# Attention with two key tiles a round, four logit banks and four probability buffers

### What is the reference?

```python
logits = (jnp.einsum('bhqd,bhkd->bhqk', q[:, :, s0:s1], k[:, :, :s1]).astype(jnp.float32)
          + log_f_cum[:, :, s0:s1, None] - log_f_cum[:, :, None, :s1])
causal = jnp.arange(s0, s1)[:, None] >= jnp.arange(s1)[None, :]
p = jax.nn.softmax(jnp.where(causal, logits, -jnp.inf), axis=-1)
outs.append(jnp.einsum('bhqk,bhkd->bhqd', p.astype(v.dtype), v[:, :, :s1]))
...
return (o * jax.nn.silu(z)) @ w_out
```

### What was edited?

The steps go two to a round. In a round TensorE first makes the logits of both steps (with rough matmuls between them), then the value sums of the two steps of the round before. `logits` has four banks and `probs` four buffers. The two banks come from `total` and `top_turned`: the key sums are written over `o` of the same query block once the gate multiplication has read it, and the turned maxima go into a bank of `rough`. VectorE's order changes with it: the gate multiplication comes at the head of the round, the third and fourth rough maxima between additions, and the normalization later.

```diff
-        probs = st.sb("probs", [P, 3, 2, BLK])
+        probs = st.sb("probs", [P, 4, 2, BLK])
...
-        logits, rough = st.ps("logits", [P, 2, BLK]), st.ps("rough", [P, 2, BLK])
+        logits, rough = st.ps("logits", [P, 2, 2, BLK]), st.ps("rough", [P, 2, BLK])
         o = st.ps("o", [P, 2, BLK])
-        total, top_turned = st.ps("total", [P, BLK]), st.ps("top_turned", [P, BLK])
+        top_turned = rough[:, 0]
...
-            probs_ok.wait(pe, p, 2 * j + h - 2)
-            out = logits[:, h, off:BLK]
+            probs_ok.wait(pe, p, 2 * j + h - 4)
+            out = logits[:, j % 2, h, off:BLK]
...
             if kb == 0:
-                gated.wait(pe, p, m - 2)
+                logged.wait(pe, p, m - 2)
...
-            if m:
-                inv_ok.wait(pe, p, m - 1)
+            gated.wait(pe, p, m)
             for h in range(2):
-                ins = nc.tensor.matmul(total[h * DH:(h + 1) * DH], ones[:, :], sum_v[:, m % 2, h], start=True, stop=True)
+                ins = nc.tensor.matmul(o[h * DH:(h + 1) * DH, m % 2], ones[:, :], sum_v[:, m % 2, h], start=True, stop=True)
...
-                for j in range(STEPS + 3):
-
-                    roughs = list(max_steps(j)) if more else []
-                    for h in range(2):
-                        if j < STEPS:
-                            exact_logits(pe, p, j, h, s)
-                        for r in roughs[h:h + 1]:
-                            rough_logits(pe, p + 1, i + s, 1 - s, r)
-                    if 1 <= j <= STEPS:
-                        sum_values(pe, p, j - 1, s)
-                    for r in roughs[2:]:
-                        rough_logits(pe, p + 1, i + s, 1 - s, r)
+                for j in range(0, STEPS + 4, 2):
+
+                    roughs = list(max_steps(j)) + list(max_steps(j + 1)) if more else []
+                    if j < STEPS:
+                        for n in range(4):
+                            exact_logits(pe, p, j + n // 2, n % 2, s)
+                            for r in roughs[n:n + 1]:
+                                rough_logits(pe, p + 1, i + s, 1 - s, r)
+                    if 2 <= j < STEPS + 2:
+                        for done in (j - 2, j - 1):
+                            sum_values(pe, p, done, s)
+                    for r in roughs[4:]:
+                        rough_logits(pe, p + 1, i + s, 1 - s, r)
...
-                for j in range(STEPS + 5):
-                    roughs = list(max_steps(j)) if more else []
+                for j in range(0, STEPS + 6, 2):
+                    roughs = list(max_steps(j)) + list(max_steps(j + 1)) if more else []
+                    for m in late(j, 3):
+                        gate(p, i, s, m)
                     for r in roughs[:2]:
                         reduce(dve, p + 1, r)
-                    for h in range(2):
-                        if (j, h) in ON_DVE:
-                            add_up(p, j, h)
-                    for r in roughs[2:]:
-                        reduce(dve, p + 1, r)
+                    for n in range(4):
+                        if (j + n // 2, n % 2) in ON_DVE:
+                            add_up(p, j + n // 2, n % 2)
+                        for r in roughs[2 + n:3 + n] if n < 2 else ():
+                            reduce(dve, p + 1, r)
                     for m in late(j, 1):
                         if m < NB - 1:
                             join(p, m)
-                    for m in late(j, 2):
-                        gate(p, i, s, m)
-                    for m in late(j, 4):
+                    for r in roughs[4:]:
+                        reduce(dve, p + 1, r)
+                    for m in late(j, 5):
                         normalize(p, m)
...
-                            pv_ok.wait(act, p, j - 3)
-                            summed(p, j - 3, h)
-                            probs_ok.done(nc.scalar.activation(probs[:, j % 3, h, off:BLK], logits[:, h, off:BLK], ACT.Exp))
-                    for m in late(j, 3):
+                            pv_ok.wait(act, p, j - 4)
+                            summed(p, j - 4, h)
+                            probs_ok.done(nc.scalar.activation(probs[:, j % 4, h, off:BLK], logits[:, j % 2, h, off:BLK], ACT.Exp))
+                    for m in late(j, 4):
```

More of the change, by code:

```diff
@@ L1730, in attention @@
         ev = lambda n, per, credit=0: Event(st, n, per, credit)
-        logits_ok, probs_ok, pv_ok = ev("logits_ok", 2 * STEPS), ev("probs_ok", 2 * STEPS, 2), ev("pv_ok", STEPS, 3)
-        v_summed, g_summed = ev("v_summed", len(ON_DVE), 6), ev("g_summed", len(ON_POOL))
+        logits_ok, probs_ok, pv_ok = ev("logits_ok", 2 * STEPS), ev("probs_ok", 2 * STEPS, 4), ev("pv_ok", STEPS, 4)
+        v_summed, g_summed = ev("v_summed", len(ON_DVE), 8), ev("g_summed", len(ON_POOL))
         joined, total_ok = ev("joined", 2 * (NB - 1), 2), ev("total_ok", NB, 2)
-        logged, inv_ok = ev("logged", NB), ev("inv_ok", NB)
+        logged, inv_ok = ev("logged", NB, 2), ev("inv_ok", NB)
         rough_ok, reduced = ev("rough_ok", MAXS), ev("reduced", MAXS, 2)
@@ L1777, in _ @@
             pool.wait_ge(rows_set[1], 2)
-            for e in (probs_ok, pv_ok, v_summed, joined, total_ok, reduced, top_ok, minus_ok, gated, u_ok):
+            for e in (probs_ok, pv_ok, v_summed, joined, total_ok, reduced, top_ok, minus_ok, gated, u_ok, logged):
                 e.give_credit(pool)
@@ L1799, in body @@
                             probs_ok.wait(pool, p, 2 * j + h)
-                            x = probs[:, j % 3, h, off:BLK]
+                            x = probs[:, j % 4, h, off:BLK]
                             if kb == 1:
@@ L1875, in rough_bank @@
         def rough_bank(j, alone):
-            return (logits if alone and j % 4 >= 2 else rough)[:, j % 2]
+            return (logits[:, 0] if alone and j % 4 >= 2 else rough)[:, j % 2]
         def rough_logits(pe, p, i, s, j, alone=False):
@@ L1884, in rough_logits @@
             q_at = slice(qb * BLK + sub * P, qb * BLK + (sub + 1) * P)
+            if j == 0:
+                minus_ok.wait(pe, p, -1)
             reduced.wait(pe, p, max(j - 4, -2) if alone else j - 2)
@@ L1919, in exact_logits @@
             q_at, k_at = slice(qb * BLK + off, (qb + 1) * BLK), slice(kb * P, (kb + 1) * P)
-            probs_ok.wait(pe, p, 2 * j + h - 2)
-            out = logits[:, h, off:BLK]
+            probs_ok.wait(pe, p, 2 * j + h - 4)
+            out = logits[:, j % 2, h, off:BLK]
             nc.tensor.matmul(out, K1[s][0:DH + 3, h, k_at], Q1[s][0:DH + 3, h, q_at], start=True, stop=False)
             if kb >= qb * NQ:
-                nc.tensor.matmul(logits[:, h, off:off + P], ident_b[:, :], mask_k[:, :], start=False, stop=False)
+                nc.tensor.matmul(logits[:, j % 2, h, off:off + P], ident_b[:, :], mask_k[:, :], start=False, stop=False)
             logits_ok.done(nc.tensor.matmul(out, K2[s][:, h, k_at], Q2[s][:, h, q_at], start=False, stop=True))
@@ L1935, in sum_values @@
                 at = slice(h * DH, (h + 1) * DH)
-                ins = nc.tensor.matmul(o[at, m % 2, off:BLK], V[s][:, kb, at], probs[:, j % 3, h, off:BLK],
+                ins = nc.tensor.matmul(o[at, m % 2, off:BLK], V[s][:, kb, at], probs[:, j % 4, h, off:BLK],
                                        start=kb == 0, stop=kb == NQ * (qb + 1) - 1)
@@ L1976, in body @@
                         sum_tiles(pe, p, m)
-                    if more and j == MAX_END + 1:
+                    if more and j == MAX_END:
                         turn_top(pe, p + 1)
@@ L1994, in add_up @@
                 probs_ok.wait(dve, p, 2 * j + h)
-                x, to = probs[:, j % 3, h, off:BLK], sum_v[:, m % 2, h, off:BLK]
+                x, to = probs[:, j % 4, h, off:BLK], sum_v[:, m % 2, h, off:BLK]
                 if kb == 0:
@@ L2059, in body @@
                             logits_ok.wait(act, p, 2 * j + h)
-                            pv_ok.wait(act, p, j - 3)
-                            summed(p, j - 3, h)
-                            probs_ok.done(nc.scalar.activation(probs[:, j % 3, h, off:BLK], logits[:, h, off:BLK], ACT.Exp))
-                    for m in late(j, 3):
+                            pv_ok.wait(act, p, j - 4)
+                            summed(p, j - 4, h)
+                            probs_ok.done(nc.scalar.activation(probs[:, j % 4, h, off:BLK], logits[:, j % 2, h, off:BLK], ACT.Exp))
+                    for m in late(j, 4):
                         total_ok.wait(act, p, m)
                         u_ok.wait(act, p, m - 1)
-                        logged.done(nc.scalar.activation(inv[:, :], total[:, :], ACT.Ln))
+                        logged.done(nc.scalar.activation(inv[:, :], o[:, m % 2], ACT.Ln))
                         logged.wait(act, p, m)
```

### What did one profiled run look like?

How to read it: one execution, slowest core, us unless ns; L and a number is a source line. 1 busy time by engine, 2 the same in 40 slices (tenths; PEclk the granted TensorE clock), 3 DMA queues, 4 the chain that set the end, 5 groups by cost and what they waited for, 6 DMA issues and landing times. The chain is left out here.

```text
span 3595.3 us, 45723 instructions
## 1 busy us (share of the span) xinstructions
PE 3215.7 (89%) x15502; PEld 2319.9 (65%) x15502; DVE 1758.8 (49%) x2795; ACT 1233.5 (34%) x2112; POOL 674.8 (19%) x666
## 2 busy tenths in 40 slices
PE   4499999999968997969999699996999999899798
PEld 2277776888857885857888578873444445444476
DVE  3534454566635664544211332116776667666433
ACT  2435555444414553233111321210434444344411
POOL 1100000233235541110000000001333323333210
PEclk7799999999989998989999899995999999999899
DMA  9712122567655654554421434218223342330243
GB/s 394 274 39 68 50 71 60 178 208 209 190 151 191 208 173 158 175 175 143 117 75 36 136 111 117 95 47 191 63 71 95 93 107 54 80 80 13 99 135 117
DMA packets 279739, 453.50 MB, mean 126 GB/s; under 512 B 75600, under 2 KB 172560, under 8 KB 270240
## 3 DMA queue, kind: packets, MB, share of 16 engines
q1 hardware_dynamic: 237792, 340.55, 31.7%
q0 software_dynamic: 26144, 94.65, 8.4%
q10 hardware_dynamic: 15600, 15.73, 1.5%
HBM read 291.50 MB, written 159.22 MB: 125 GB/s over the span
## 5 line engine op out<-in xcount | busy, mean ns | idle before, releaser
L2062 ACT ACTIVATE at_probs<-at_logits 128x512 f32<-128x512 f32 (+3 forms) x640 | 334.4, 533 | 461.5 <-PE at_logits L1925 377.9
L309 PE MATMUL pa_y<-pa_h_high,pa_w_high 128*128 128x512 f32 x1056 | 428.7, 406 | 28.9 <-DVE pa_w_low L618 22.3
L1899 DVE TENSOR_REDUCE at_partial<-at_rough 128x1 f32<-128x512 f32 (+1 forms) x600 | 356.4, 608 | 177.9 <-PE at_rough L1890 108.4
L311 PE MATMUL pa_y<-pa_h_high,pa_w_low 128*128 128x512 f32 x1056 | 420.2, 398 | 0.0
L310 PE MATMUL pa_y<-pa_h_low,pa_w_high 128*128 128x512 f32 x1056 | 420.1, 398 | 0.0
L1807 POOL TENSOR_TENSOR at_sum_g<-at_sum_g,at_probs 128x512 f32<-128x512 f32 (+2 forms) x240 | 250.6, 1061 | 408.6 <-ACT at_probs L2062 407.0
L1936 PE MATMUL at_o<-at_probs,at_V 128*64 128x512 f32 (+3 forms) x1280 | 311.5, 565 | 3.5 <-ACT at_probs L2062 3.5
L1922 PE MATMUL at_logits<-at_Q,at_K 67*128 67x512 f32 (+3 forms) x640 | 272.5, 426 | 28.1 <-issue 13.1
L1887 PE MATMUL at_rough<-at_K,at_Q 66*128 66x512 f32 (+1 forms) x600 | 241.2, 408 | 50.0 <-DMA at_K<-s_Fp 47.5
L1925 PE MATMUL at_logits<-at_Q,at_K 128*128 128x512 f32 (+3 forms) x640 | 257.9, 403 | 0.0
L309 PEld LDWEIGHTS pa_y<-pa_h_high,pa_w_high 128*128 128x128 f32 x1056 | 200.0, 189 | 82.0 <-issue 27.8
(11 more groups left out here) (331 smaller groups left out, 5408.4 us busy)
## 6 DMA issues: line engine op xcount, KB each, us to landing
at_Q<-s_Q SPq DMA_DIRECT2D x96, 256.0 KB, 6.1
s_qkv<-pa_sil POOLq DMA_DIRECT2D x16, 1024.0 KB, 6.5
pa_sil<-s_qkv SPq DMA_DIRECT2D x16, 1024.0 KB, 6.9
dr_kv<-s_qkv SPq DMA_DIRECT2D x16, 1024.0 KB
s_K<-pk_parts SPq DMA_DIRECT2D x32, 512.0 KB, 8.0
s_Q<-pb_parts SPq DMA_DIRECT2D x32, 512.0 KB, 8.0
at_K<-s_K SPq DMA_DIRECT2D x32, 512.0 KB, 5.2
pa_wraw<-in_a_w_in_dram ACTq DMA_DIRECT2D x15, 1024.0 KB, 5.9
```

The lines of the kernel that those rows point to most:

```text
L309: nc.tensor.matmul(out, w_high[:, k], h_high[:, k], start=k == 0, stop=False)
L311: ins = nc.tensor.matmul(out, w_low[:, k], h_high[:, k], start=False, stop=k == KC - 1)
L1899: reduced.done(nc.vector.tensor_reduce(partial[:, h, qb * NQ + sub, grp:grp + 1], rough_bank(j, alone)[:, 0:width], AX.X, ALU.max))
L2062: probs_ok.done(nc.scalar.activation(probs[:, j % 3, h, off:BLK], logits[:, h, off:BLK], ACT.Exp))
```

### How long did it take before?

| | before |
|---|---|
| time, median of 3 runs | 3604.94 us (3596.3 to 3618.21) |
| profiled execution, its own time | 3596.84 us |
| span in the profile | 3595.3 us |
| TensorE matmuls busy in the span | 3215.7 us (89%) |
| 2620 to 2720 us (attention), busy of 100 us | TensorE 98.04, VectorE 76.33, ScalarE 43.11, GpSimd 35.58 |
| granted TensorE clock, 2620 to 2720 us | 0.99 |
| rough maxima (L1899), mean of one | 608 ns |
| exponential (L2062), mean of one | 533 ns |
| value sums (L1936), busy | 311.5 us in 1280 entries |
| TensorE waits, 2500 to 3300 us: for the next pair's gate rows (DMA) | 24.5 us, 4 times |
| the same, for probabilities before logits (L1922) | 6.3 us |
| the same, for the rough maxima (L1899) | 2.6 us |

### What was predicted before the run?

The prediction took TensorE to bound the attention stage. From 3605 us it subtracted 48 us for fewer passages and for banks and buffers, and added 14 us for key sums and next pair's rows: 3571 us, range 3545 to 3602.

### Did it help?

Run time stayed within half a per cent, down by 0.46%.

| | before | after |
|---|---|---|
| time, median (20 runs each) | 3604.6 us (3593.78 to 3623.47) | 3588.2 us (3579.03 to 3595.73) |
| ratio | | 0.9954, 95% interval 0.9942 to 0.9965 |
| span in the profile | 3595.3 us | 3583.7 us |
| VectorE's additions, mean of one | 606 ns (L2001) | 788 ns (L2003) |

The account below looks back on a forecast made before the run.

Parts of the forecast that it names:

- fewer passages between wide and 64-column matmuls: TensorE, attention: value sums of two steps side by side save 160 passages of 0.28 us, 45 us.
- the additional banks and buffers: Attention: four logit banks and four probability buffers take away TensorE's short waits for ScalarE and VectorE, 2 to 4 us.
- key sums wait for the gate multiplication: Ends of the eight pairs: key sums in the outputs' bank wait, about 1.2 us each with hand-over, 10 us lost.
- the wait for the next pair's rows: Attention: this 24.5 us wait ends with a transfer, so some 4 us of what is won is given back.
- TensorE sets the pace: Attention stage: TensorE is the bound, busy 98.04 of 100 us, against VectorE 76.33 and ScalarE 43.11.
- The waits for maxima: TensorE's short waits for VectorE, 2.6 us, counted within the 2 to 4 us gain from banks and buffers.
- what goes against it: Attention: losses from key sums waiting for the gate and from the next pair's rows, 14 us together.
- The prediction's rival: Attention: TensorE waits about 0.5 us for VectorE's maxima in each of 160 rounds, clock falls: about 3640 us; slower 0.11.

### Why was the prediction right or wrong?

The prediction said 3571 us: 45 us won by fewer passages between wide and 64-column matmuls, 2 to 4 us by the additional banks and buffers, 10 us lost at the ends of pairs, where key sums wait for the gate multiplication, and 4 us in the wait for the next pair's rows. Measured were 3588 us, 16 us less than before.

- **That TensorE sets the pace, and that the passages are what the change saves: right, and near in size.** With the value sums of the two steps put apart again and all else kept, the kernel took 3638 us, 50 us more than the changed one; in the trace the attention grew by 46.5 us (36.4 us from step 4 to the end of seven pairs, 6.6 us in the last pair, the rest at pairs' starts). That is 152 passages (there and back) at 0.31 us. Against the kernel before it is 146 passages (312 to 166), 45 us: the forecast had 160 at 0.28 us, so that its 45 us were met is partly luck. The Trainium skill, TensorEngine Tiling (Array Packing), section Key Properties, says that changing the tiling mode drains TensorE; the trace agrees that there is a price, about 0.3 us for the way there and back. The type of numbers changes at the same places, from f32r to f32, and no run here separates the two.
- **That more banks and buffers take waits from TensorE (2 to 4 us): the right way, and too small.** TensorE waited for probabilities for 6.3 us before logits and for 3.5 us before value sums, some 10 us in all; after the change neither wait is left. In the last pair, the changed kernel with the value sums apart takes 83.5 us where the kernel before takes 83.3 us, although its key sums come 2.2 us later. The waits for maxima, which the prediction counted with these, did not shrink but grew.
- **The failed step is the sum of what goes against it.** It had 14 us: 10 for the key sums and 4 for the next pair's rows. The rest of the change costs 34 to 35 us even after those 10 us won by the buffers: that is how much slower than before the changed kernel is with its value sums apart (3638 against 3603 us, 907.4 against 873.3 us in the trace's attention). The traces of the changed kernel and of the one before show these parts.
  - The key sums at a pair's end start 2.5 us after the last value sums, instead of 0.4 us: 8 x 2.1 = 17 us, not 10. The prediction counted the gate and a hand-over. It missed that the gate stands behind the normalization of the block before in VectorE's order, and that behind ScalarE's two activations.
  - TensorE waits for rough maxima 17.4 instead of 6.2 us, 11 us more, which had no term. The prediction's rival, a wait of half a microsecond for maxima in every round, had the right engine and the wrong place: it is some tenths in the few rounds at a block's end, where joins (1.28 us) and gate (0.68 us) stand ahead of the maxima. This place is read from the timelines; no run moved joins or gate. That the maxima are late through slower additions is ruled out: with GpSimd's additions cut to 8 columns, VectorE's fell from 788 to 594 ns, and time and waits stayed (3588 us; 8.7 against 8.6 us). With four maxima put ahead of the additions the waits rose to 31.2 us and the time to 3642 us.
  - The wait for the next pair's rows grew from 24.5 to 31.2 us, 7 us and not 4.
  - At pairs' starts TensorE spent 99 us at half its clock (1.2 GHz granted), against 65 us before. The prediction had the clock only in its rival, and no run shows what it cost here.
- **The sum again, by the trace:** 45 us won by fewer passages and 10 us by waits for probabilities, 17, 11 and 7 us given back, is 20 us won; the trace shows 12.4 us (873.3 to 860.9 us), the medians 16. Of the 8 us between, an estimate from the same parts puts some 6 at pairs' starts, where the additional half clock lies; what took them stays open.
- **The wait for the next pair's rows decides what the others are worth.** With the last key sums of a pair put into a bank of the rough logits, so that they need no gate, the wait for the gate (15.6 us) fell away and the wait for rows grew from 31.2 to 46.4 us; the time stayed at 3589 us. Only with those rows loaded earlier was the same edit worth something (3567 to 3555 us).

**The main cause of the outcome:** fewer passages win some 45 us on TensorE, as forecast, and waits of TensorE for VectorE that the same change brings take 28 us of it back: 17 us at the pairs' ends, where the key sums wait for a gate multiplication that stands behind a normalization, and 11 us for late maxima.

How much of the 16 us the clock took isn't settled. With the next pair's rows loaded earlier in both, the kernel before takes 3564 us and the changed one 3567 us, and at half clock they spend 30 and 82 us of the seven pairs. The wait at a pair's end alone doesn't explain it: with the same loads and the last key sums in a bank of the rough logits, so that this wait is gone, it is still 75 us.

### What carries over to other kernels?

Where full-width f32r and 64-column f32 matmuls alternate, each way there and back has a price (0.3 us here), and putting neighbours of one kind together is worth it on an engine that sets the pace. When a buffer is freed by sharing another's bank, follow the new wait back through the whole program order of the engine that ends it, not only through the one instruction named in it. And before a wait is mended, ask which wait stands next: here a late load took over all that one mended wait had won, until the load was moved too.

### What did the runs show of the hardware?

- A 512-column f32r matmul of full width takes 0.24 us from start to start beside others of its kind, 0.32 us right behind a bf16 matmul of the same width, 0.33 us right ahead of 64-column f32 matmuls and 0.34 us right behind them, before and after the change alike.
- At a place where TensorE had waited 2.2 us, and mostly run narrow and short matmuls before, a granted clock of half followed within 2 us, where the kernel before kept full clock (0.53 against 1.00 in the mean). Wide 512-column matmuls then came every 0.43 instead of 0.24 us. Without that wait the changed kernel fell to half in the same pair too, for 10.2 instead of 13.7 us and within a wait of 4.0 us for rows; so these runs don't tell which wait it is, or whether it is a wait.
- VectorE's additions of two f32 operands took 606 ns in the mean before, 788 ns in the changed kernel and 992 ns with the maxima first, where 195 of 288 run beside GpSimd's work instead of 167, and 594 ns beside a GpSimd with 8-column additions; GpSimd's own went from 1061 to 1254 ns with the change. The Trainium skill, SBUF — State Buffer, section SBUF: two separate sides, describes the pair of ports that the two share as an exclusive lock; these runs show the slowing that it leads one to expect, and not its form. In the changed kernel it cost no time (3588 us with and without).
- Issue order of loads alone, with no byte less, was worth 41 us to the kernel before (3605 to 3564 us).
